# Transformer block on eight cores: the convolution's weight chunks in loads of two chunks and in the large slots

### Which function is being tuned?

```python
mod = (silu_c @ w_ada[l] + b_ada[l])[:, None, :]      # w_ada: 2048 x 12288
h = rms_norm(x, g_mix_pre) * (1 + sc1) + sh1
p = h @ w_in                                          # keys/values, queries, then 3 * 512 columns for the convolution
...
oa = global_attention_latent(qa, ka, va, kac, vac)
ob = window_attention_latent(qb, kb, vb, kbc, vbc, sink)
oc = short_conv(cols(p, OFF_CONV, 3 * CONV_CH), conv_w)
y = jnp.concatenate([oa, ob, oc], axis=-1) @ w_out
x = x + gt1 * rms_norm(y, g_mix_post)
h2 = rms_norm(x, g_ffn_pre) * (1 + sc2) + sh2
x = x + gt2 * rms_norm((silu(h2 @ w_gate) * (h2 @ w_up)) @ w_down, g_ffn_post)
```

### Which lines change?

The convolution's sixteen chunks come as eight transfers of 2 MB, two chunks in each. They go to the large slots 20 to 24 (over single slots 0 to 7, 12 and 13), whose lives now begin at the first of these loads and no longer at the first of `w_out`; the slots 25 and 26 still begin at `w_out`. The single slots 8, 9 and 11 stay for the `w_ada` loads between them. The even units have no load of their own; `c_unit` takes its half of the tile that its pair's load filled.

```diff
--- before.py
+++ after.py
@@ -94,10 +94,12 @@
 
 WIDE = 5
 WIDE_LAST = [max(u for u in range(U_KV) if u % WIDE == n) for n in range(WIDE)]
-SLOT_LIVES = ([(s, U_KV, U_O, WIDE_LAST[s // 2]) for s in range(8)] +
+SLOT_LIVES = ([(s, U_KV, U_C + 1, WIDE_LAST[s // 2]) for s in range(8)] +
               [(s, U_KV + 1, U_A + 3, "x_used") for s in (16, 17)] + [(s, U_KV + 1, U_Q, "x_used") for s in (14, 18, 19)] +
-              [(s, U_Q + 2, U_O, "kv_used") for s in (11, 12, 13)] + [(9, U_Q + 3, U_O, "ada_first_used")] +
+              [(s, U_Q + 2, U_O if s == 11 else U_C + 1, "kv_used") for s in (11, 12, 13)] + [(9, U_Q + 3, U_O, "ada_first_used")] +
               [(8, U_Q + 1, U_O, "mix_gate_used")])
+
+C_SLOTS = (20, 21, 22, 23, 24)
 
 BROAD_LIVES = ((20, U_ONE, (0, 1)), (21, U_ONE, (2, 3)), (22, U_ONE, (4, 5)), (23, U_ONE, (6, 7)),
                (24, U_D + 7, (12, 13)), (25, U_D + 3, (8, "gate_used")), (26, U_D + 1, "h2_made"))
@@ -118,7 +120,7 @@
 
 def no_load(item):
 
-    return item[0] == "w" and U_KV <= item[1] < U_Q
+    return item[0] == "w" and (U_KV <= item[1] < U_Q or U_C <= item[1] < U_O and (item[1] - U_C) % 2 == 0)
 
 
 def key_user(q):
@@ -135,6 +137,8 @@
         return 0.0
     if u < U_KV:
         return 3.0 if u < TT else 2.0
+    if U_C <= u < U_O:
+        return 2.0
     if u >= U_O:
         return 0.5 if u >= U_LAST else 1.0 if u >= U_ONE else 1.5 if U_G <= u < U_D and (u - U_G) % PIECES == PIECES - 1 else 2.0
     return 1.0
@@ -148,7 +152,7 @@
         loaded += load_size(item)
         if item[0] == "k":
             continue
-        waiting.append((item, loaded + (2 if item[0] == "w" and U_KV <= item[1] < U_A else 0)))
+        waiting.append((item, loaded + (2 if no_load(item) and not U_A <= item[1] < U_Q else 0)))
         left = []
         for (kind, n), landed in waiting:
             after = n - 1 if kind == "w" else {0: U_KV - 1, ADA_AT_KEYS: U_Q - 1}.get(n, -1)
@@ -178,9 +182,11 @@
     for n, item in enumerate(STREAM):
         if item[0] == "w" and item[1] < U_KV or no_load(item):
             continue
-        if item == ("w", U_O):
+        if item in (("w", U_C + 1), ("w", U_O)):
             ends = {v[0]: v[3][0] for v in lives}
             for s, end, halves in BROAD_LIVES:
+                if (s in C_SLOTS) != (item == ("w", U_C + 1)):
+                    continue
                 if halves in gates:
                     gate, when = halves, gates[halves]
                 else:
@@ -188,14 +194,15 @@
                     lives.append([s, n - 1, place["w", end], gate, max(gates.get(last[1], 0) or used[last] for last in gate)])
                     continue
                 lives.append([s, n - 1, place["w", end], (("life", gate),), when])
-            for s, gate in LAST_SLOTS:
+            for s, gate in LAST_SLOTS if item == ("w", U_O) else ():
                 lives.append([s, place["w", U_ONE] - 1, place["w", U_END], (("life", gate),), used["w", gate]])
         if item == ("w", U_LAST):
             ends = {v[0]: v[3] for v in lives}
             for s in range(U_END - U_LAST):
                 over = ends[BROAD_LIVES[s // 2][0]]
                 lives.append([s, n - 1, place["w", U_END], over, max(used[last] for last in over)])
-        life = min((v for v in lives if v[1] < n < v[2]), key=lambda v: v[4])
+        wide = load_size(item) > 1
+        life = min((v for v in lives if v[1] < n < v[2] and (n >= place["w", U_O] or (v[0] in C_SLOTS) == wide)), key=lambda v: v[4])
         s, _free, _, last, _when = life
         fills[s] = fills.get(s, 0) + 1
         slot[item], fill[item], before[item] = s, fills[s], last
@@ -549,7 +556,8 @@
                     q = u - U_Q
                     load(to[:, :].rearrange("p (i n) -> p i n", i=2), v_in[:, 2 * q:2 * q + 2, 2 * BANK:4 * BANK])
                 elif u < U_O:
-                    load(to[:, :], v_in[:, u - U_C, 4 * BANK:8 * BANK])
+                    k = u - U_C
+                    load(to[:, :].rearrange("p (i n) -> p i n", i=2), v_in[:, k - 1:k + 1, 4 * BANK:8 * BANK])
                 elif u < U_G:
                     q = u - U_O
                     load(to[:, :].rearrange("p (i n) -> p i n", i=2), v_out[:, 2 * q:2 * q + 2, :])
@@ -1255,7 +1263,7 @@
 
             def c_unit(u):
                 k = u - U_C
-                w = arrived(u)
+                w = arrived(u + 1 - k % 2)[:, D * (k % 2):D * (k % 2) + D]
                 x = own[:, k, 1:33], own[:, k, 33:65], own[:, k, 0:HALO:HALO - 1]
                 for b, parts in enumerate((((0, 0), (1, 0), (0, 2), (2, 0)), ((0, 1), (1, 1), (1, 2), (2, 2)))):
                     for j, (part, n) in enumerate(parts):
```

### What does the profiler show before the change?

How to read it: one execution, slowest core, us unless ns; L and a number is a source line. 1 busy time by engine, 2 the same in 40 slices (tenths; PEclk the granted TensorE clock), 3 DMA queues, 4 the chain that set the end, 5 groups by cost and what they waited for, 6 DMA issues and landing times.

```text
span 886.5 us, 6221 instructions; the slowest of 8 cores (883.0 to 886.5 us)
## 1 busy us (share of the span) xinstructions
PE 678.9 (77%) x2683; PEld 251.1 (28%) x2683; DVE 216.4 (24%) x231; ACT 102.3 (12%) x161; POOL 34.4 (4%) x36
## 2 busy tenths in 40 slices
PE   0566579999999648989896967678876687687665
PEld 0132124434445202235242422223222223122111
DVE  0111014557777667235033100000000002000001
ACT  1632017000000111222031000001000001000000
POOL 4000002000700000000000000000000000000000
PEclk9767859999997657888798899897999889988998
DMA  9999999999999999999999999999999999999995
GB/s 278 329 346 344 352 331 323 350 336 337 342 345 331 347 340 328 342 344 340 329 344 348 348 343 349 329 348 347 344 345 345 346 343 339 345 348 335 335 339 174
DMA packets 35132, 297.14 MB, mean 335 GB/s; under 512 B 3940, under 2 KB 4632, under 8 KB 10016
## 3 DMA queue, kind: packets, MB, share of 16 engines
q1 hardware_dynamic: 34128, 296.27, 98.0%
q10 hardware_dynamic: 496, 0.43, 0.2%
q0 software_dynamic: 480, 0.05, 0.0%
HBM read 296.20 MB, written 0.52 MB: 335 GB/s over the span
## 4 chain that ended last, share of the span: by engine, by line
DMA 79%; PE 15%; DVE 3%; SPq 1%; issue 1%; ACT 0%; DVEq 0%; ACTq 0%
DMA stage<-in_w_ada 20%; DMA broad<-in_w_up 12%; DMA wide<-in_w_ada 12%; DMA broad<-in_w_gate 11%; DMA stage<-in_w_in 7%; DMA stage<-in_w_down 6%; PE PS L1465 6%; DMA broad<-in_w_down 6%; DMA broad<-in_w_out 5%; PE PS L1151 4%; PE PS L1264 2%; DVE acc L879 1%; PE PS L1173 1%; PE PS L1363 1%; DVE acc_first L879 1%
## 5 line engine op out<-in xcount | busy, mean ns | idle before, releaser
L1465 PE MATMUL PS<-broad,h 128*64 128x512 f32 x704 | 191.9, 662 | 58.3 <-DMA broad<-in_w_up 30.2
L1226 PE MATMUL PS<-stage,xT 128*128 128x512 f32 x320 | 149.1, 628 | 1.7 <-ACT rawB L630 1.7
L1465 PEld LDWEIGHTS PS<-broad,h 128*64 128x64 f32 x704 | 61.6, 148 | 186.0 <-issue 98.2
L1226 PEld LDWEIGHTS PS<-stage,xT 128*128 128x128 f32 x320 | 63.6, 201 | 84.8 <-issue 81.8
L879 DVE SCALAR_TENSOR_TENSOR acc<-stage,sil,acc 128x2048 f32<-128x2048 f32 x30 | 71.4, 2380 | 37.5 <-DMA stage<-in_w_ada 37.3
L1173 PE MATMUL PS<-wide,silp 128*32 128x512 f32 x256 | 48.8, 902 | 37.6 <-DMA wide<-in_w_ada 36.7
L1110 DVE COPY both<-PS 128x512 f32<-128x512 f32 (+1 forms) x6 | 3.8, 681 | 253.1 <-PE PS L1465 253.1
L1151 PE MATMUL PS<-broad,hid 128*64 128x512 f32 x192 | 50.4, 673 | 19.2 <-DMA broad<-in_w_down 17.8
L1151 PE MATMUL PS<-stage,hid 128*64 128x512 f32 x144 | 34.8, 604 | 17.4 <-DMA stage<-in_w_down 17.4
L1264 PE MATMUL PS<-stage,own 128*32 128x512 f32 (+1 forms) x256 | 36.9, 702 | 3.2 <-DMA stage<-in_w_in 3.0
L879 DVE SCALAR_TENSOR_TENSOR acc_first<-stage,sil,acc_first 128x2048 f32<-128x2048 f32 x15 | 35.8, 2384 | 11.6 <-DMA stage<-in_w_ada 11.6
(11 more groups left out here) (198 smaller groups left out, 379.7 us busy)
## 6 DMA issues: line engine op xcount, KB each, us to landing
stage<-in_w_ada SPq DMA_DIRECT2D x64, 1024.0 KB, 19.7
wide<-in_w_ada SPq DMA_DIRECT2D x16, 2048.0 KB, 29.9
stage<-in_w_in SPq DMA_DIRECT2D x32, 1024.0 KB, 26.4
broad<-in_w_gate SPq DMA_DIRECT2D x16, 2048.0 KB, 32.6
broad<-in_w_up SPq DMA_DIRECT2D x16, 2048.0 KB, 36.0
broad<-in_w_down SPq DMA_DIRECT2D x12, 2048.0 KB, 30.6
stage<-in_w_down SPq DMA_DIRECT2D x18, 1024.0 KB, 13.4
broad<-in_w_out SPq DMA_DIRECT2D x8, 2048.0 KB, 25.3
```

Of the source, the lines that this page charges most:

```text
L1226: last = mm(PS[:, bank, :], xT[:, k, P * t:P * t + P], columns(k), start=(k == 0), stop=(k == KC - 1))
L1465: last = mm(PS[half_rows(q % 2), q // 2, :], h2[:, k, :], w[:, c:c + BANK], start=(k == 0), stop=(k == KC - 1))
```

### What were the times without the change?

| | |
|---|---|
| time, median of 2 runs | 888.73 us (888.72 to 888.73) |
| the profiled execution: its own time, its span | 888.28 us, 886.5 us |
| spans of the 8 cores | 883.0 to 886.5 us |
| PE, DVE, ACT busy | 678.9 us (77%), 216.4 us (24%), 102.3 us (12%) |
| read from HBM by this core | 296.20 MB, 335 GB/s over the span |
| chain that ended last | DMA 79%, PE 15%, DVE 3% |
| the change's loads, the stage's `w_in` | x32 (8 keys and values, 8 queries, 16 convolution), 1024 KB each |

### What was expected?

The prediction took the weights' one DMA queue as the bound: 888.7 us + 0 (bytes) + 0 (issues) + 0 to 2 us (thin queue) minus up to 1 us (steadier depth) gave 888.8 us, range 885.5 to 892.5 us.

### What happened to the run time?

New time over old: 1.007, so slower.

| | before | after |
|---|---|---|
| time, median | 889.03 us (37 runs, 887.63 to 899.91) | 895.66 us (38 runs, 892.66 to 905.66) |
| spans of the 8 cores, profiled execution | 883.0 to 886.5 us | 888.9 to 894.9 us |
| this core's rate over the span | 335 GB/s | 332 GB/s |
| chain that ended last | DMA 79%, PE 15%, DVE 3% | DMA 78%, PE 13%, DVE 4%, SPq 3% |

The ratio after to before is 1.007, with a 95% interval from 1.005 to 1.0091: the change makes the kernel slower by 0.7%, some 6 us. The ratio leaves disturbed executions out; the medians don't.

The account below looks back on a forecast made before the run.

Parts of the forecast that it names:

- That the queue sets the time here: Convolution stage, 350 to 430 us: the weights' one queue was taken as the bound, DMA share 0.98 to 1.01.
- that TensorE has spare time in this stage: Convolution stage, 350 to 430 us: TensorE was said to have spare time while the queue's engines don't rest.
- That bytes and transfer sizes would cost and bring nothing: Convolution's w_in loads: the same 16 MB in 8 transfers instead of 16, rows still 8 KB; 0 us for bytes.
- That the queue would not run dry: Convolution's loads: of about 9 MB under way, losing 3 to 4 MB of depth leaves 5 MB, 15 us of work.
- a moment with a thin queue: Term of the sum for the convolution's loads, whose slots free by pairs: 0 to 2 us added.
- That the depth would later be larger: First w_out load: waits for eight used chunks, not ten or eleven; issued at about 388 us instead of 409.54 us.
- That TensorE would get its first chunk some 3 us later and catch up: Start of the convolution: TensorE's first chunk comes some 3 us later, made up before w_out lands.
- The strongest way to a slower end: First large loads: pairs hold w_ada halves VectorE uses late, the queue runs dry, 10 to 20 us lost, about 903 us.

### Why was the prediction wrong?

The main cause: the weights' one DMA queue, which sets the time, ran dry for part of the stretch from 390 to 410 us. The change left three single slots to the six w_ada loads that stand between the convolution's loads, so the fourth of them waited for VectorE to use the first, 33 us on the slowest core, and kept everything behind it from being issued. VectorE's first use also came some 8 us later than before, as the attention begins after chunk 6, which now lands with chunk 7. From 385 to 415 us each of the eight cores moved 274 GB/s in the mean where it moved 341 GB/s before, 5.9 us of transfer time, and the kernel became 0.7% slower (ratio 1.007, 1.005 to 1.0091). With the division of slots changed to four large and five single ones, and the 2 MB loads kept, the ratio was 1.000 (0.9988 to 1.0011).

Point by point:

- **That the queue sets the time here** was right. It is why 5.9 us of missing transfers come out as some 6 us, although TensorE was busy all through the hole and the queue ran at the old rate behind it (343 GB/s beside 342 GB/s). The remark beside it, that TensorE has spare time in this stage, holds only in part: before the change TensorE was busy for all of the time from 355 to 370 us and from 395 to 425 us.
- **That bytes and transfer sizes would cost and bring nothing** was right: 296.27 MB before and after, and with 2 MB loads and enough single slots no difference was measured. The page "DMA: Bandwidth & Descriptors" of the Trainium skill, in its rules for kernel authors, asks for at least 1 MiB per DMA; with 1 MB and with 2 MB the full queue ran at 337 to 341 GB/s in this stretch, which agrees in that 1 MB was enough.
- **That the queue would not run dry** was the step that failed. The prediction counted depth: 13 MB of slots, about 9 MB under way, a loss of 3 to 4 MB from pairs, so 15 us of work left, and 0 to 2 us in the sum for a moment with a thin queue. That term came out at 5.9 us. It was priced by how long a pair takes to be used, some 3 us for each MB, and not by who frees the three single slots. That is VectorE, once for each attention step, which before the change began at 386 us. The prediction named the three slots and the six loads and never asked what the fourth would wait for. A wait of 33 us is more than the some 27 us of work that were out by 364 us, counted up to 391 us, where the DMA share fell.
- **That the depth would later be larger, the first w_out load going out at about 388 us and not at 409.54 us**, was wrong for the same reason: it went out at 408.10 us with the change, because the issue order is one line and the w_ada loads stand ahead of it. Its own slot had been free since chunk 7 was used, at about 394.8 us; the line was not. The reading behind this step was off as well: the first w_out load had been taken to wait for ten or eleven used chunks, but before the change it waited 17.0 us for VectorE, which had to use the fourth of the six w_ada loads first (its addition ended at 409.46 us). The kernel before thus already had a long wait for this user, harmless because enough loads had gone out ahead of it; the change moved such a wait into the middle of the convolution's loads and made it longer.
- **That TensorE would get its first chunk some 3 us later and catch up** was right for the first chunk (363.3 us in place of 360.7 us) but looked at the wrong one. Chunk 6, after which the attention begins, came with chunk 7 and was multiplied at 385.47 us and not at 379.07 us. A late start of this kind alone cost nothing: with single 1 MB loads and an even chunk made to wait for its odd one, VectorE's first addition moved from 386 to 393 us and the ratio was 0.9994 (0.9969 to 1.002). The three single slots alone, with 1 MB loads, cost nothing either (0.999, 0.997 to 1.0009), though SyncE issued nothing for 22 us: the wait ended at 388.5 us, 2 to 3 us before the queue ran dry in the changed kernel. Neither part alone made the loss.
- **The strongest way to a slower end** had the right user, VectorE with its late use of w_ada loads, and the wrong place and wait. It was put at the first large loads, whose slots lie over halves filled by w_ada loads, and priced at 10 to 20 us; those loads went out from 340.7 us on with no hole in the execution read here. (In one later execution of the changed kernel the first of them did wait 19.7 us for VectorE on one core; what that costs is not known.) The load held back was the sixth large one, whose own slot was free: the w_ada load ahead of it in the order had none. That cost 6 us, and the range to 892.5 us had no room for it.

How sure the two-part account is: in the changed kernel, putting the first of the six w_ada loads behind the load of chunks 6 and 7, for which the attention waits, halved the loss (ratio 1.0038, 1.0025 to 1.0051), and putting both parts into the kernel with 1 MB loads made a hole in the same place (297 GB/s from 385 to 415 us). The time of that last kernel, 1.0026 with an interval from 0.9992 to 1.006, doesn't prove a loss by itself, and its hole is about two thirds as deep as that of the change (worth 3.8 us and 5.9 us). So that the two parts suffice for the whole loss is not shown. That the rest comes from the order, in which the pair of chunks 10 and 11 stands behind both the fourth and the fifth w_ada load, fits the times of the issues but was not tried alone.

### What carries over to other kernels?

Where all loads go out in one order, slots split into classes must be checked class by class: for each load, find the user that frees its slot and when that user comes, and compare the longest such wait with the work that is under way at that moment. Here waits of 17 us (before the change) and of 22 us (three single slots, 1 MB loads) cost nothing, and one of 33 us cost 6 us. Total bytes of buffer don't tell it; here 13 MB in both kernels, and moving 2 MB from the large class to the small one was worth 0.7%. A load whose consumer is slow and tied to another engine's progress wants slots to spare, or a place behind loads whose slots are free.

### What did the runs show of the hardware?

While one core's queue was empty, another core moved more than its usual 340 GB/s. The windows of the kernel after from 400 to 402.5 us, core 2 and then core 3:

```profile
400.00:402.50 2.50, 2.50 (x24) 2.18 (x26) 1.24 (x5) 1.11 (x3) 0.00 (x0) 1.00 0.09 13
```

```profile
400.00:402.50 2.50, 2.50 (x25) 1.66 (x28) 1.41 (x5) 1.99 (x4) 0.00 (x0) 1.00 0.97 400
```

Core 3 moved 400 GB/s at a share of 0.97 while core 2 moved 13. The changed kernel with the first of the six w_ada loads put behind the load of chunks 6 and 7 shows it longer and on all four pairs of cores. From 410 to 415 us, with a thin queue on cores 1, 2, 4 and 7, these moved 139 to 233 GB/s and the cores beside them, 0, 3, 5 and 6, moved 413 to 424 GB/s; from 415 to 420 us, with all queues full again, all eight moved 274 to 316 GB/s. Cores 4 and 5:

```profile
410.00:415.00 5.00, 5.00 (x42) 3.19 (x38) 2.82 (x8) 1.96 (x5) 0.00 (x0) 1.00 0.43 139
```

```profile
410.00:415.00 5.00, 5.00 (x45) 3.20 (x38) 2.77 (x4) 2.65 (x7) 0.00 (x0) 1.00 1.01 424
```

So a DMA share of 1.00 at 340 GB/s does not say that the engines themselves can do no more. Not every short stretch follows it: in the kernel after, from 405 to 407.5 us, core 0 moved 419 GB/s beside 334 GB/s on core 1. The page "DMA: Bandwidth & Descriptors" of the Trainium skill, in its section on measured bandwidth, says that its single-core numbers hold with the pair's other core idle, and that each gets about half of the memory's bandwidth when both stream; these lines agree, as far as stretches of 2.5 and 5 us can show it. After the change the cores' holes fell nearly together, in the main between 390 and 410 us, so little could be won back by it.
